# VectorE's tick of a recurrent head: level steps ahead of the gate finishing for all four heads instead of two

**Trace summary.** The page is one execution under the profiler, slowest core; times in us unless marked ns, Lnnn a source line. Parts: engine busy times, 40 slices in busy tenths (PEclk is TensorE's granted clock), DMA queues, the critical chain, the costliest instruction groups (busy, mean ns, idle before and its releaser), DMA issues.

```text
span 1190.5 us, 23028 instructions
## 1 busy us (share of the span) xinstructions
PE 1165.8 (98%) x8965; PEld 1147.1 (96%) x8965; DVE 883.1 (74%) x1506; ACT 532.6 (45%) x1189; POOL 242.2 (20%) x190
## 2 busy tenths in 40 slices
PE   9899999999999999999999999999999999999996
PEld 9899989899998999999999999999999999999996
DVE  5988587675769756799777887888897565577676
ACT  6666756755242654565222322322222244455542
POOL 1000020101020000000133364765673020000011
PEclk9999999999999999999999999999999999999999
DMA  9431101005484344252554648666865386775466
GB/s 303 122 92 37 36 19 38 19 2 101 62 104 112 91 135 133 73 151 68 153 161 154 193 163 254 228 224 218 248 231 166 112 265 187 218 243 180 144 154 111
DMA packets 174011, 169.77 MB, mean 143 GB/s; under 512 B 23144, under 2 KB 126328, under 8 KB 173376
## 3 DMA queue, kind: packets, MB, share of 16 engines
q1 hardware_dynamic: 171728, 164.78, 47.4%
q0 software_dynamic: 2176, 3.52, 1.9%
HBM read 116.73 MB, written 52.58 MB: 142 GB/s over the span
## 4 chain that ended last, share of the span: by engine, by line
PE 81%; DVE 11%; ACT 4%; issue 3%; DMA 1%; SPq 0%; ACTq 0%; DVEq 0%
PE pair L1958 34%; PE pair L1998 19%; PE pair L1700 13%; PE pair L1917 7%; PE pair L1829 1%; PE pair L1775 1%; DVE hqk L2219 1%; DVE ast L2330 1%; DVE w_lo L2424 1%; PE pair L1790 1%; PE pair L1814 1%; PE pair L1794 1%; DVE hqk L2214 1%; DVE mix L2496 1%; PE pair L1846 1%
## 5 line engine op out<-in xcount | busy, mean ns | idle before, releaser
L1958 PE MATMUL pair<-act_hi,w_hi 128*128 128x258 f32 x704 | 199.1, 283 | 1.1 <-DVE u_tmp L2574 1.1
L1958 PE MATMUL pair<-act_hi,w_lo 128*128 128x258 f32 x704 | 198.6, 282 | 0.0
L1958 PE MATMUL pair<-act_lo,w_hi 128*128 128x258 f32 x704 | 198.6, 282 | 0.0
L1998 PE MATMUL pair<-a_ring,w_hi 128*128 128x258 f32 x1056 | 191.6, 284 | 0.5 <-DVE mix L2634 0.4
L1700 PE MATMUL pair<-act_hi,w_hi 128*128 128x344 f32 x528 | 176.6, 334 | 1.5 <-DVE act_lo L2077 0.9
L1700 PE MATMUL pair<-act_hi,w_lo 128*128 128x344 f32 x528 | 168.7, 319 | 0.0
L1700 PE MATMUL pair<-act_lo,w_hi 128*128 128x344 f32 x528 | 168.4, 319 | 0.0
L1998 PEld LDWEIGHTS pair<-a_ring,w_hi 128*128 128x128 f32 x1056 | 163.1, 189 | 1.5 <-DVE mix L2634 0.8
L1197 ACT ACTIVATE w_hi<-rawx 128x512 fp32r<-128x512 f32 (+3 forms) x100 | 70.0, 700 | 199.7 <-PE pair L1958 79.4
L1958 PE MATMUL pair<-mix_r,w_hi 128*128 128x258 f32 x528 | 149.3, 283 | 0.0
L1958 PE MATMUL pair<-s_hi,w_hi 128*128 128x258 f32 x528 | 149.1, 282 | 0.0
(11 more groups left out here) (349 smaller groups left out, 2639.1 us busy)
## 6 DMA issues: line engine op xcount, KB each, us to landing
raw<-w_up_dram SPq DMA_DIRECT2D x26, 512.0 KB, 5.2
a_in<-h_sums SPq DMA_DIRECT2D x44, 258.0 KB, 3.5
rawx<-w_gate_dram SPq DMA_DIRECT2D x22, 512.0 KB, 5.3
w_quarter<-w_down_dram SPq DMA_DIRECT2D x44, 256.0 KB, 3.8
w_sums<-w_quarter SPq DMA_DIRECT2D x44, 256.0 KB, 4.8
rawx<-w_sums SPq DMA_DIRECT2D x44, 256.0 KB, 3.9
raw<-w_in_dram SPq DMA_DIRECT2D x18, 512.0 KB
h_scratch<-mix SPq DMA_DIRECT2D x23, 258.0 KB, 2.1
```

The source lines that it names most:

```text
L1958: mm = pe.matmul(pair[psum_pair(n)][:, s, 0:QW], a[:, r, half + k, :], b, start=(k == 0 and i == 0), stop=(k == 3 and i == 2))
L1998: mm = pe.matmul(dpair(mt)[:, s, 0:a.shape[1]], b[:, cut], a, start=(m == 0 and n == 0), stop=(m == HALVES - 1 and n == 2))
```

**Starting point.**

| what | value |
|---|---|
| time before, median of 3 | 1195.76 us (1195.07 to 1197.54) |
| profiled execution, its own time | 1192.52 us |
| profiled execution, span | 1190.5 us |
| TensorE matmul busy | 1165.8 us (98%) |
| VectorE busy | 883.1 us (74%) |
| ScalarE busy | 532.6 us (45%) |
| GpSimd busy | 242.2 us (20%) |
| granted TensorE clock, mean | 0.998 |
| TensorE waiting for the decay line, by the waits view | 6.3 us in 5 waits |

**Computes.**

```python
h = _rmsnorm(x, g_pre_mix)
aq, ak, av, rq, rf, ri, rg = jnp.split(h @ w_in, SPLIT_POINTS, axis=-1)
...
a, k_new, v_new = ...                       # windowed attention with sinks
f = lb + (1.0 - lb) * jax.nn.sigmoid(rf)    # forget gate, 4 heads of 128
qr = jax.nn.silu(rq)                        # swish query
o, S_new = _hgrn2_scan(qr, log(f), 1.0 - f, ri, S0)
o = o * lax.rsqrt(jnp.mean(o * o, axis=-1, keepdims=True) + EPS) * rec_norm
o = o * jax.nn.silu(rg)                     # swish output gate
mix = jnp.concatenate([a, o], axis=-1) @ w_out
x = x + _rmsnorm(mix, g_post_mix)
...
```

**Modification.** VectorE runs the level steps of a tick ahead of `unit_finish` when the condition `levels_first` holds. Before, it held only for heads 2 and 3; now it holds for every level of every head. In ticks 56, 58, 60 (head 0) and 74, 76, 78 (head 1) the finishing of a query unit thereby moves from ahead of the level to behind it. No instruction is added, removed or changed in size.

```diff
             finish = tick % 2 == 0 and 0 < tick // 2 <= UNITS - CH
-            levels_first = any(step[0] == "level" and step[1] >= NREC - 2 for step in recurrence_steps(tick))
+            levels_first = any(step[0] == "level" for step in recurrence_steps(tick))
             if finish and not levels_first:
                 unit_finish(tick // 2 - 1)
             for step in recurrence_steps(tick):
                 ...
             if finish and levels_first:
                 unit_finish(tick // 2 - 1)
```

**After the run.** Change in run time: +0.19%.

| | before | after |
|---|---|---|
| median of 20 runs, us | 1195.12 (1192.39 to 1197.88) | 1198.14 (1196.08 to 1201.44) |
| ratio | | 1.0019, 95% interval 1.0011 to 1.0027 |
| profiled execution, span, us | 1190.5 | 1196.7 |
| TensorE busy, us | 1165.8 | 1171.5 |
| VectorE busy, us | 883.1 | 888.3 |

The account below looks back on a forecast made before the run. The prediction took TensorE, busy for 98% of the span, as the bound: no gain from its two waits, a cost of 2 x 0.5 = 1.0 us, about a quarter off for slack, +0.8 us: 1196.5 us, range 1194.8 to 1198.6.

Parts of the forecast that it names:

- the profile's releaser: TensorE's 1.01 us wait, once each in heads 0 and 1: ScalarE's key move ends it, not VectorE's decay; no gain.
- the mechanism of the loss: VectorE's level ticks, heads 0 and 1: key step still starts at 172.76 us, finishing falls behind; later work slips up to 0.5 us.
- how often: Heads 0 and 1: the slip of up to 0.5 us comes once in each head, 2 x 0.5 = 1.0 us.
- the slack: Slack in the ticks of heads 0 and 1 takes perhaps a quarter off the 1.0 us cost, leaving +0.8 us.
- The strongest slower case: All three finishing ticks of heads 0 and 1 lose 0.5 us each, nothing made up: +3.0 us, 1198.8 us.

**Why the time rose, and where the prediction was right and wrong.**

**The main cause.** VectorE runs its instructions in the program's order. In four ticks, two in each of heads 0 and 1, the last step of a recurrence level on VectorE, the key step, needs a copy of keys that ScalarE makes only after the attention work of its own tick. The finishing of a swish gate, work of about 0.5 us that is ready by then, used to fill the time until that copy was there. With the level first, the step ahead of the key step, the merge of scores, ends earlier, the key step waits in front of the finishing, and the finishing, whose input was long ready, stands behind it. The four waits were 0.51, 0.49, 0.52 and 1.00 us, 2.52 us together; 0.23 us of another wait, for the finishing's tanh in head 1, went away; that leaves 2.29 us. TensorE's work from head 0's first level scores to head 1's state products took 104.06 us before and 106.41 us after, +2.35 us, and the timed runs rose by a ratio of 1.0019 (1.0011 to 1.0027), 2.3 us. With the finishing put between merge and key step, where it fills the wait again, this work took only 0.54 us more than before. With ScalarE's copy moved ahead of the attention exponentials it took the changed order 103.49 us, 0.16 us less than the old order with the same early copy.

**Right: the profile's releaser was the wrong one.** The prediction held that TensorE's two waits of 1.01 us ahead of a level's scores ended with ScalarE's copy and not with VectorE's decay, which the profile named, and that an earlier decay would win nothing. After the change the decay ended at 172.08 us, and TensorE still began at 173.27 after waiting 1.01 us; ScalarE's copy had ended at 173.17. With the copy alone issued earlier, in the old order, the waits fell to 0.37 and 0.38 us, and then the decay, ending 0.06 us ahead of TensorE's start, was the real releaser.

**Right: the mechanism of the loss.** The prediction said that the key step would start no earlier while the finishing fell behind it, and that later work would slip by 0.5 us in such a tick. VectorE's wait in the first of them was 0.51 us. The slip took the path that was named: ScalarE's next tanh began 0.94 us later than in the trace before, where the tanh of the tick itself had been 0.46 us late; the next key copy began 0.95 us later, and TensorE's scores two ticks on 0.93 us later, 0.09 us behind the end of that copy.

**Wrong: how often, and how much is made up.** The prediction counted one such tick in each of the two heads, 1.0 us, and took a quarter off for slack: +0.8 us, 1196.5 us. There were two in each head, and the last was 1.00 us long, so that the waits came to 2.52 us. The prediction had read one tick in detail and not gone through the other even level ticks; the third level tick of each head has the same copy behind the same attention work. In head 1 the last of these ticks has no attention query left to split, so VectorE reached the key step earlier still, and its wait was twice as long. That the time fell into the range is owed to the room left for a larger loss, not to the sum.

**Wrong: the slack.** The prediction took a quarter off for slack; next to nothing was made up. VectorE was busy for 29.3 us of the 34 us around head 1's levels before (226 to 260 us). A wait of 0.32 us of TensorE appeared ahead of level 5 of head 0, and one of 0.85 us ahead of the last level of head 1. Read off the starts of the level scores, TensorE lost 0.48, 0.42, 0.44 and 0.86 us by the four ticks, where VectorE's net waits were 0.51, 0.49, 0.52 and 0.77 us, and 0.07 us in the first level tick of each head.

**The strongest slower case** in the prediction, +3.0 us because all six finishing ticks lose 0.5 us each, was close in size (2.3 us) and not in kind: the first level tick of each head lost next to nothing. With the level first in those two ticks alone TensorE's work from head 0's first level scores to head 1's state products took 0.12 us longer. The measured time of 1198.14 us lies in the range, near its upper end of 1198.6, and the ratio of 1.0019 within 0.2%, though its interval crosses that bound.

The Trainium skill states the rule behind the main cause on its page "PSUM — Partial Sum Buffer", section "Engine vs sequencer instructions": the queues of ScalarE and VectorE are strict first in, first out. This trace agrees: after the change VectorE sat idle for 0.51 us ahead of the key step, while the finishing, whose tanh had been written at 170.95 us, did not start before 174.01.

**What to carry to other kernels.**

Before work is moved behind a wait on an engine that runs in order, ask what filled that wait: an instruction without a partner to wait for is worth most just ahead of one that has to wait, and here four waits of 0.5 to 1.0 us in two ticks of each of two heads cost nearly their full sum, 2.3 us. If the level is wanted first, the late partner has to come early too; with ScalarE's copy ahead of its attention work both orders were within 0.16 us of each other. And count such a cost over every tick in which the pattern returns, not only in the one that the profile shows as a wait.

**What the runs showed of the hardware that was not expected.**

Heads 2 and 3 run the same order in both kernels, yet the profiled execution of the changed one lost some 3.8 us there, in three places where TensorE's granted clock fell. The first is shown closely: TensorE waited 1.8 us ahead of a level's scores at about 300 us, and that wait is in both traces. Before, the granted clock stayed at full:

```profile
295.00:300.00 5.00, 3.16 (x21) 2.69 (x20) 4.17 (x14) 0.87 (x4) 0.00 (x0) 1.00 1.53 242
300.00:305.00 5.00, 5.00 (x40) 4.80 (x39) 4.93 (x14) 1.42 (x5) 0.00 (x0) 1.00 0.98 31
```

After, in slices of 1 us around that wait (columns: slice, its length, busy time and instructions of TensorE, its weight loads, VectorE, ScalarE and GpSimd, granted clock, DMA share, GB/s):

```profile
300.00:301.00 1.00, 0.08 (x1) 0.08 (x1) 1.00 (x3) 0.00 (x0) 0.00 (x0) 1.00 1.18 302
301.00:302.00 1.00, 1.00 (x8) 0.89 (x8) 1.00 (x2) 0.00 (x0) 0.00 (x0) 1.00 1.18 158
302.00:303.00 1.00, 1.00 (x4) 0.87 (x4) 0.97 (x5) 0.00 (x0) 0.00 (x0) 0.51 1.25 65
303.00:304.00 1.00, 1.00 (x5) 1.00 (x5) 1.00 (x4) 0.69 (x3) 0.00 (x0) 0.50 0.93 40
304.00:305.00 1.00, 1.00 (x5) 1.00 (x4) 0.96 (x3) 0.46 (x3) 0.00 (x0) 0.50 0.80 38
```

For about three microseconds behind the wait the clock was at its lower level, 1.2 GHz, and the 128x344 matmuls took 0.49 us instead of 0.32. The time from this level's scores to the next grew by 1.4 us. The other 2.5 us went in the levels of head 3, where the clock fell twice more, at about 364 to 367 and 374 to 377 us, while it was 1.00 throughout before:

```profile
360.00:365.00 5.00, 3.22 (x19) 2.97 (x18) 4.93 (x8) 1.21 (x3) 1.58 (x1) 0.85 0.51 51
365.00:370.00 5.00, 5.00 (x31) 5.00 (x30) 4.96 (x15) 0.19 (x1) 0.00 (x0) 0.81 0.00 0
370.00:375.00 5.00, 4.89 (x35) 4.64 (x34) 4.86 (x13) 1.86 (x4) 0.00 (x0) 0.87 0.79 219
```

The Trainium skill, on the page "TensorE: Matmul & The Clock Gate", section "Part 1: The HAM clock gate (the "warmup" mystery)", lists two states in its table, one at 1.2 GHz and one at 2.4 GHz; the slices agree, at 0.50 and 1.00. The profiled executions with the early key move, in either order, and the one with the level first in two ticks show the same step of 1.1 to 1.4 us at the same place, and the one with the finishing inside the level, with the same wait, does not. Over the timed executions with a clock on record the mean granted clock is 0.9954 for the kernel before (35) and 0.9952 for the changed one (20). So this is not the change's doing; it is a scatter of some microseconds between executions, as large as what was to be measured, and the reason why a stretch at full clock, and not the spans of single profiles, was compared. What makes the clock fall in one execution and not in another stays open.
